# A two-layer block on one core: modulation chunks in a buffer of their own, branch squares summed on VectorE, shift rows placed later

## The diff under test

The sixteen modulation chunks get a single slot outside the ring, in memory that the convolution left free, first filled when the state-space branch is done; the ring of four then holds gate and branch weights alone, two rounds ahead. VectorE takes the modulation chunks at other points of a round: before the branch products and after them. The branch squares move to round 0: VectorE sums four of them into one tile, and TensorE sums each of the two tiles over partitions with one matmul in round 1 in place of eight. The inverse roots are formed in rounds 1 and 2 and the tiles are split in rounds 2 and 3. The first modulation sum on TensorE stands after round 3 and no longer inside round 4; the attention branch is split before the silu of z; the router's shift rows come after two output tiles and no longer before the first. The diff, cut to its core:

```diff
-        for which in range(2):
-            for b in range(4):
-                j = 4 * which + b
-                plan_mix(f"gate{j}", w_in, C_G + 1024 * which + 256 * b)
-                plan_ada(1 + j // 4, 2 * j % DK)
-                plan_mix(f"branch{j}", io["w_ssm_o" if which else "w_attn_o"][0], 256 * b)
-                plan_ada(1 + j // 4, (2 * j + 1) % DK)
-        for j in range(4):
-            plan_mix(f"out{j}", io["w_out"][0], 256 * j)
+        def plan_pair(j):
+
+            if j < 8:
+                plan_mix(f"gate{j}", w_in, C_G + 256 * j)
+                plan_mix(f"branch{j}", io["w_ssm_o" if j >= 4 else "w_attn_o"][0], 256 * (j % 4))
+            else:
+                for i in range(2):
+                    plan_mix(f"out{2 * (j - 8) + i}", io["w_out"][0], 256 * (2 * (j - 8) + i))
+
+        plan_pair(0)
+        plan_pair(1)
+        for j in range(8):
+            for i in (2 * j, 2 * j + 1):
+                plan_ada(1 + i // DK, i % DK)
+            plan_pair(j + 2)
...
-        slots, in_slot = [], [[] for _ in range(RING)]
+        slots, in_slot = [], [[] for _ in range(RING + 1)]
+        n_ring = n_dense - n_early - len(ada_chunks)
         for i in range(len(chunks)):
-            if i < n_early:
+            if i in ada_chunks:
+                slot = RING
+            elif i < n_early:
                 slot = i % RING
-            elif i < n_dense or i >= n_main:
-                slot = (i - (n_early if i < n_dense else n_main)) % LATE_RING
-            else:
+            elif i < n_dense:
+                slot = (i - n_early - sum(a < i for a in ada_chunks)) % LATE_RING
+            elif i < n_main:
                 slot = (i - n_dense) % RING
                 if slot < LATE_RING:
-                    slot = (slot + n_dense - n_early) % LATE_RING
+                    slot = (slot + n_ring) % LATE_RING
+            else:
+                slot = (i - n_main) % LATE_RING
             slots.append((slot, in_slot[slot][-1] if in_slot[slot] else None, 16 * (len(in_slot[slot]) + 1)))
             in_slot[slot].append(i)
 
+
+        ADA_AT = 12 * T + 96
+        slot_in = [S[f"ring{i}"] for i in range(RING)] + [S["narrow_in"]]
+        ADA_LEFT = 64
+
+        def slot_landed(i):
+            slot, _, landed = slots[i]
+            return slot_in[slot], landed + (ADA_LEFT if slot == RING else 0)
+
         def slot_view(slot):
+            if slot == RING:
+                return work[:, ADA_AT:ADA_AT + SLOT]
             return ring[:, slot, :] if slot < LATE_RING else work[:, ROOM - (RING - slot) * SLOT:ROOM - (RING - slot - 1) * SLOT]
 
...
+                if i == ada_chunks[0]:
+                    sp.wait_ge(S["y"], 2 * TT)
                 if i in (n_dense + LATE_RING, n_dense + LATE_RING + 1):
                     sp.wait_ge(S["dense"], DENSE["out"] + DK)
                 dst = slot_view(slot)[:, 0:k * n].rearrange("p (k n) -> p k n", k=k)
-                sp.dma_start(dst, src).then_inc(S[f"ring{slot}"], 16)
+                sp.dma_start(dst, src).then_inc(slot_in[slot], 16)
...
+        y_total = Again(S["ki_mean"], 1)
+
+        y_squares = [work[:, at - T:at] for at in (oT_hi_at, oT_hi_at - T)]
...
-                if j == 4:
-                    pe_modulation(pe, 1, ada)
                 if j == 1:
                     for g in range(SG):
-                        bank = psum[2 + g]
-                        for i in range(4):
-                            pe_square(pe, SQ["ssd"] + 4 * g + i, ones, bank, start=i == 0, stop=i == 3)
+                        pe.wait_ge(S["sq_mm"], SQ["ssd"] + 4 * g + 4)
+                        pe.matmul(psum[2 + g][:, :], ones, y_squares[g], start=True, stop=True).then_inc(y_total.sem, 1)
                 for i in range(2):
                     if j < 4:
                         pe_split_dense(pe, 2 * j + 1, i, oT_hi, oT_lo, o_low if j == 0 and i == 0 else None)
                     else:
                         pe_split_dense(pe, 2 * j + 1, i, yT_hi, yT_lo, y_low if j == 4 and i == 0 else None)
+                if j == 3:
+                    pe_modulation(pe, 1, ada)
             pe_modulation(pe, 2, ada)
-            pe.wait_ge(S["mix"], 16)
-            pe_router_rows(pe)
             for tile in range(DK):
                 pe_split_dense(pe, 16 + tile // 2, tile % 2, mixedT_hi, mixedT_lo, mixed_low if tile == 0 else None)
+                if tile == 1:
+                    pe_router_rows(pe)
                 if tile:
                     pe_router_tile(pe, tile - 1)
             pe_router_sums(pe)
             pe_router_tile(pe, DK - 1)
 
         def act_mix(act):
+            act.wait_ge(S["y_mm"], 2 * TT)
+            for tile in range(4):
+                act.activation(oT_hi[:, tile, :], oT[:, tile, :], ACT.Copy, scale=1.0).then_inc(o_up.sem, 1)
+            act_mix_upper(act, 1)
             for tile in range(DK):
                 act.wait_ge(S["z"], tile + 1)
                 act.activation(zT[:, tile, :], zT[:, tile, :], ACT.Silu).then_inc(S["zs"], 1)
-            act.wait_ge(S["y"], 2 * TT)
-            for tile in range(4):
-                act.activation(oT_hi[:, tile, :], oT[:, tile, :], ACT.Copy, scale=1.0).then_inc(o_up.sem, 1)
             for j in range(8):
                 gv = gate_buf[j % 2]
-                act_mix_upper(act, 2 * j + 1)
+                if j:
+                    act_mix_upper(act, 2 * j + 1)
                 if j >= 2:
                     act.wait_ge(S["mix"], 2 * j - 2)
+                else:
+                    act.wait_ge(S["y"], 2 * TT)
                 for i in range(2):
                     d = DENSE["mix"] + 4 * j + i
                     act.wait_ge(S["dense"], d + 1)
                     act.activation(gv[:, i, :], psum[6 + d % 2][:, :], ACT.Sigmoid).then_inc(S["gate"], 1)
                 act_mix_upper(act, 2 * j + 2)
-                if j == 1:
-                    act.wait_ge(S["yz"], DK)
-                    for g in range(SG):
-                        for i in range(4):
-                            act_square(act, SQ["ssd"] + 4 * g + i, yT[:, 4 * g + i, :])
-                        act_rsqrt(act, RS["ssd"] + g)
-                if j == 2:
+                if j == 0:
                     for tile in range(DK):
+                        act.wait_ge(S["yz"], tile + 1)
+                        act_square(act, SQ["ssd"] + tile, yT[:, tile, :])
+                if j in (1, 2):
+                    act_rsqrt(act, RS["ssd"] + j - 1)
+                if j in (2, 3):
+                    for tile in range(4 * (j - 2), 4 * (j - 2) + 4):
                         act.wait_ge(S["yT"], tile + 1)
                         act.activation(yT_hi[:, tile, :], yT[:, tile, :], ACT.Copy, scale=1.0).then_inc(y_up.sem, 1)
             for tile in range(DK):
...
                 act.activation(mixedT_hi[:, tile, :], mixedT[:, tile, :], ACT.Copy, scale=1.0).then_inc(mixed_up.sem, 1)
             act_router_load(act)
             act.wait_ge(S["sh_dup"], 4)
-            for q in range(2):
-                act.wait_ge(S["sh_turn"], q + 1)
-                act.activation(sh_row[:, 512 * q:512 * q + 512], psum[3 + q][:, :], ACT.Copy, scale=1.0).then_inc(S["sh_row"], 1)
             for tile in range(DK):
                 if tile % 2 == 0 and tile < DK - 2:
                     act_mix_upper(act, 17 + tile // 2)
                 act.wait_ge(S["x1"], tile + 1)
                 act_square(act, SQ["x1"] + tile, xT[:, tile, :])
                 act.activation(hT[:, tile, :], xT[:, tile, :], ACT.Copy, scale=gain_f[:, tile:tile + 1]).then_inc(S["hf"], 1)
+                if tile == 1:
+                    for q in range(2):
+                        act.wait_ge(S["sh_turn"], q + 1)
+                        act.activation(sh_row[:, 512 * q:512 * q + 512], psum[3 + q][:, :], ACT.Copy, scale=1.0
+                                       ).then_inc(S["sh_row"], 1)
                 if tile:
                     act_router_tile(act, tile - 1)
 
...
             dve.tensor_tensor(mixedT_lo[:, tile, :], mixedT[:, tile, :], mixedT_hi[:, tile, :].bitcast(F32), ALU.subtract
                               ).then_inc(mixed_low.sem, 1)
 
+        def dve_branch_squares(dve, n):
+            g, i = divmod(n, 4)
+            dve.wait_ge(S["sq"], SQ["ssd"] + n + 1)
+            now = sq[:, (SQ["ssd"] + n) % 2, :]
+            if i == 0:
+                dve.tensor_copy(y_squares[g], now).then_inc(S["sq_mm"], 1)
+            else:
+                dve.wait_ge(S["sq_mm"], SQ["ssd"] + n)
+                dve.tensor_tensor(y_squares[g], y_squares[g], now, ALU.add).then_inc(S["sq_mm"], 1)
+
         def dve_mix(dve):
+            for tile in range(4):
+                dve.wait_ge(*o_up.at(tile + 1))
+                dve.tensor_tensor(oT_lo[:, tile, :], oT[:, tile, :], oT_hi[:, tile, :].bitcast(F32), ALU.subtract
+                                  ).then_inc(o_low.sem, 1)
+            dve_mix_lower(dve, 1)
             for tile in range(DK):
```

(56 more changed lines are left out.)

## The computation

```python
def first_block(...):
    mod = cond @ w_ada[l] + b_ada[l]
    sh_m, sc_m, g_m, sh_f, sc_f, g_f = jnp.split(mod[:, None, :], 6, axis=-1)
    ...
    y_attn = _dsa_attention(...) @ w_attn_o[l]
    y_ssd = _mamba2_ssd(...) @ w_ssm_o[l]
    g_attn, g_ssd = jnp.split(gate_logits, 2, axis=-1)      # gate_logits: columns of h @ w_in
    mixed = jax.nn.sigmoid(g_attn) * y_attn + jax.nn.sigmoid(g_ssd) * y_ssd
    x = x + g_m * (mixed @ w_out[l])
    h = _rms(x, norm_ffn[l]) * (1.0 + sc_f) + sh_f
    x = x + g_f * _moe(h, w_router[l], b_router[l], ...)

def _mamba2_ssd(...):                                       # its end
    ...
    y = y.reshape(Bsz, L, SSM_INNER) * jax.nn.silu(z)
    yg = y.reshape(Bsz, L, SSM_GROUPS, SSM_INNER // SSM_GROUPS)
    yg = yg * lax.rsqrt(jnp.mean(yg * yg, axis=-1, keepdims=True) + EPS)
    return yg.reshape(Bsz, L, SSM_INNER) * norm_w
```

## Where the time went without the edit

| what | before |
|---|---|
| median of three runs | 2813.85 us (2812.36 to 2815.66) |
| the profiled execution's own time / its span | 2808.49 us / 2806.5 us |
| PE busy, DVE busy, ACT busy | 2545.7 us (91%), 1835.8 us (65%), 1381.0 us (49%) |
| granted clock of TensorE, mean over the span | 0.949 |
| mixing stage, 540 to 740 us: PE busy | 173.7 of 200 us |
| 740 to 760 us: PE busy, granted clock | 12.12 of 20 us, 0.59 |
| one multiply-add of a modulation chunk on DVE (128x2048) | 2.35 us |
| one 128x512 square, product or sum on DVE or ACT | 0.62 to 0.75 us |
| ACT waiting for weights to land (w_ssm_o, w_in, w_attn_o), 560 to 920 us | 35.7, 27.4, 12.5 us |

### One profiled run, no edit

One profiled execution on the slowest core, in us unless ns is written; L12 is line 12 of the kernel. 1 busy time (PEld: TensorE's weight loads), 2 busy tenths in 40 slices (PEclk: granted clock), 3 DMA queues, 4 the chain that ended last, 5 costly groups with the idle time before them and its releaser, 6 DMA issues. The chain is left out here.

```text
span 2806.5 us, 29200 instructions
## 1 busy us (share of the span) xinstructions
PE 2545.7 (91%) x10958; PEld 1880.9 (67%) x10958; DVE 1835.8 (65%) x2572; ACT 1381.0 (49%) x1893; POOL 108.7 (4%) x52
## 2 busy tenths in 40 slices
PE   5998779979878999999999999999979999989877
PEld 3443335547766777777777777777759978767656
DVE  5348854654447888888888888888963356546653
ACT  3432232331235666676666667666744442335552
POOL 0000000000001000000000000000140000000000
PEclk8988979989888999999999999999989999999988
DMA  7210010234446999999999999999972232322220
GB/s 239 89 60 0 15 45 30 66 114 168 134 141 229 357 363 357 361 358 360 359 366 356 355 366 360 362 355 365 414 284 84 92 119 76 90 83 75 64 57 30
DMA packets 207908, 575.44 MB, mean 205 GB/s; under 512 B 14825, under 2 KB 126569, under 8 KB 172497
## 3 DMA queue, kind: packets, MB, share of 16 engines
q1 hardware_dynamic: 187504, 516.56, 50.2%
q10 hardware_dynamic: 13344, 31.77, 3.0%
q0 software_dynamic: 6912, 25.17, 2.8%
HBM read 552.99 MB, written 20.47 MB: 204 GB/s over the span
## 5 line engine op out<-in xcount | busy, mean ns | idle before, releaser
L1924 DVE TENSOR_TENSOR rounded_ring<-ring,rounded 128x1024 fp32r<-128x1024 f32 x448 | 522.5, 1220 | 28.1 <-ACT rounded L1918 23.7
L1815 PE MATMUL bank<-rounded 128*128 128x512 f32 x1408 | 456.1, 405 | 2.9 <-ACT rounded L1918 2.9
L1918 ACT ACTIVATE rounded<-ring 128x1024 fp32r<-128x1024 f32 x448 | 439.0, 1061 | 2.3 <-DMA ring<-in_w_dn 2.2
L1817 PE MATMUL bank<-rounded 128*128 128x512 f32 x1408 | 435.8, 391 | 0.0
L1815 PEld LDWEIGHTS bank<-rounded 128*128 128x128 f32 x1408 | 260.8, 189 | 78.8 <-issue 19.3
L1817 PEld LDWEIGHTS bank<-rounded 128*128 128x128 f32 x1408 | 265.5, 189 | 57.2
L1924 DVE TENSOR_TENSOR rounded_end<-work,rounded 128x1024 fp32r<-128x1024 f32 x256 | 296.2, 1220 | 0.1
L1820 PE MATMUL bank<-rounded_ring,rounded 128*128 128x512 f32 x896 | 277.4, 391 | 3.2 <-DVE rounded_ring L1924 3.2
L139 PE MATMUL bank<-h_hi,w_hi 128*128 128x512 f32 x576 | 239.1, 415 | 30.4 <-DVE y_lo L3030 13.7
L1918 ACT ACTIVATE rounded<-work 128x1024 fp32r<-128x1024 f32 x256 | 250.0, 1059 | 2.6 <-DMA work<-in_w_dn 2.6
L139 PE MATMUL bank<-h_hi,w_lo 128*128 128x512 f32 x576 | 227.8, 396 | 0.0
(11 more groups left out here) (390 smaller groups left out, 3946.5 us busy)
## 6 DMA issues: line engine op xcount, KB each, us to landing
ring<-in_w_gu SPq DMA_DIRECT2D x192, 1024.0 KB, 6.7
work<-in_w_gu SPq DMA_DIRECT2D x64, 1024.0 KB, 5.8
work<-in_w_dn SPq DMA_DIRECT2D x64, 1024.0 KB, 6.7
ring<-in_w_dn SPq DMA_DIRECT2D x64, 1024.0 KB, 7.1
ring<-in_a_w_in SPq DMA_DIRECT2D x24, 1024.0 KB, 5.2
ring<-in_w_ada SPq DMA_DIRECT2D x22, 1024.0 KB, 6.7
ring<-in_w_in SPq DMA_DIRECT2D x20, 1024.0 KB, 5.2
expert_rows<-work ACTq DMA_DIRECT2D x31, 512.0 KB, 7.1
```

The lines of the kernel that those rows point to most:

```text
L1815: pe.matmul(bank[:, :], lo, w_hi[:, n * 512:(n + 1) * 512], start=first, stop=False)
L1817: pe.matmul(bank[:, :], hi, w_hi[:, n * 512:(n + 1) * 512], start=False, stop=False)
L1918: act.activation(e_w_hi[h % E_HALVES], w, ACT.Copy).then_inc(S["e_hi"], 1)
L1924: dve.tensor_tensor(w_lo, w, e_w_hi[h % E_HALVES].bitcast(F32), ALU.subtract).then_inc(S["e_lo"], 1)
```

## A guess before measuring

TensorE was taken to set the time in the mixing stage, waiting for weights, squares and modulation. Savings of 35 us less 17 us of new waits gave 18 us, so 2795 us, range 2780 to 2809.

## Timing with the edit

New time over old: 0.9896, so faster.

| | before | after |
|---|---|---|
| median of the four timed runs | 2814.3 us | 2784.52 us |
| lowest to highest | 2812.36 to 2815.66 us | 2783.56 to 2787.03 us |
| time / span of the profiled execution | 2808.49 / 2806.5 us | 2783.56 / 2781.8 us |

The ratio is 0.9896, with a 95% interval of 0.9879 to 0.9913: faster by 29.8 us, 1.0% (24.5 to 34.1 us). The profiled spans differ by 24.7 us. The profiled execution of before was quicker than the four timed ones, so about 5 us of the difference between the medians can't be located in a trace.

A forecast was written before the change was run, and what follows sets the result against it.

The forecast's parts named there:

- the end of the stage: Between last branch tile and first output tile: about 12 us of the 20 go, 4 come back as matmuls, 8 saved.
- The squares: Between round 1's gate and branch: two matmuls replace sixteen, so about 22 us of the 23.7 us hole go.
- Weights against VectorE: Gates fetched a round earlier take some 5 us off rounds 1 to 3; TensorE's new waits on VectorE cost about 17.

## Review

### Why the prediction was right, and where a size was off

The prediction was 2795 us, 18 us less than before, with a range of 2780 to 2809; measured were 2784.52 us against 2814.3. The direction and the mechanism were right. The term for the end of the stage was too small, and two others were too small as well but cancelled.

**The main cause** is that two holes of TensorE in the mixing stage closed. Between the gate of round 1 and its branch TensorE had stood 23.7 us at the branch squares, and stands there 1.2 us. Between the last branch tile and the first output tile 19.9 us passed, and 3.3 us pass now. That is 39.1 us; 14.3 us came back in the rest of the stage, and from its first gate matmul to the last addition into x 24.7 us are left (280.6 to 255.9 us), which the span of the profiled execution shows to its end (2806.5 to 2781.8 us). The experiments bear out both, net of what each hole gives back elsewhere: putting the squares back on the new kernel cost 14.0 us by the medians and 9.4 us within those marks, and changing only the end of the stage in the old kernel gave 15.5 us by the medians and 10.9 us within them.

**The squares: right.** The prediction took out 22 us for the sums of eight squares that become two sums (it read the sixteen records of them as sixteen sums); 22.5 us went. Not all of that is owed to the move: with the squares put back on the new kernel the hole was 15.7 us and not 23.7, as the weights ahead of the squares had landed by then and the sums ran at a higher granted clock (0.89 against 0.64).

**Weights against VectorE: right in sum, by luck.** It gave 5 us to gates fetched a round earlier and took 17 us for VectorE's waits on a single slot, 12 us net. Outside the two holes the rounds became 11.9 us longer (gate 0 to the end of gate 1 by 4.4 us, branch 1 to the end of branch 7 by 7.5 us). By TensorE's waits in the rounds, for the lower parts of weights and for banks, both terms were some 9 us too small: 14.6 us of old waits went, and 26.1 us of new ones came. These errors cancelled. The cause of the new waits is the named one, VectorE. Waits of DVE in 533 to 660 us, before and after:

```profile
DVE rounded_ring L1342 <- ACT rounded_middle L1332: 34.2, 5, 13.0
```

```profile
DVE work L555 <- DMA work<-in_w_ada: 19.1, 4, 7.0
...
DVE rounded_ring L1370 <- ACT rounded_middle L1360: 5.7, 3, 4.2
```

VectorE's wait for weights behind ScalarE fell from 34.2 to 5.7 us, and a wait of 19.1 us for modulation chunks took part of its place, at points where TensorE stood behind it: 6.7 us ahead of the gates of round 1, and 7.2 and 11.4 us ahead of the branches of rounds 2 and 3. The longest wait for a chunk, 7.0 us, had two parts: VectorE was done with the chunk before it at 600.87 us, but SyncE issued the next one only at 604.34, behind weights whose own slot came free later, and then it took 7.2 us to land. With the inverse root put ahead of the chunk in rounds 1 and 2 the kernel took 2770.53 us, 14.0 us less, about as much as had been given back. So it was mostly the order on VectorE that cost, and not the added work. The Trainium skill, DMA: Bandwidth & Descriptors, Rules for kernel authors, says to issue a transfer early, compute, and wait for its semaphore late; this run agrees, as the two chunks were worth those 14.0 us when they were waited for behind the root and no longer ahead of it. The slot itself was worth little: with the chunks back in the ring of weights the kernel took 2789.8 us, 5.3 us more.

**The end of the stage: mis-sized.** This is the term that was off. The prediction saved 8 us there, 12 of the gap less 4 for shift rows that move. It took the 7 us of the last modulation for fixed, and counted only the wait and the shift rows ahead of the output. The marks show 16.5 us of the gap gone and 2.4 us back, 14.1 us net. Three stretches of the gap before, then the gap after; the columns are the stretch, its length, busy time (and records) of PE, PEld, DVE, ACT and POOL, granted clock, DMA share, GB/s.

```profile
740.30:747.00 6.70, 0.05 (x1) 0.00 (x0) 6.63 (x9) 1.26 (x2) 0.00 (x0) 0.75 0.59 176
747.00:754.00 7.00, 6.93 (x32) 6.90 (x32) 1.22 (x3) 0.00 (x0) 0.00 (x0) 0.50 0.47 152
754.00:760.20 6.20, 5.04 (x25) 5.02 (x25) 1.78 (x14) 3.08 (x4) 0.00 (x0) 0.50 0.00 0
```

```profile
729.40:732.70 3.30, 3.30 (x33) 3.30 (x31) 2.68 (x4) 0.99 (x2) 0.00 (x0) 1.00 0.61 186
```

**What stays open.** The medians differ by 29.8 us, and the stretch from the first gate matmul to the last addition by 24.7 us. The other 5 us are within the scatter of the kernel before: its profiled execution took 2808.49 us, 5.8 us under the median of the four timed ones, and eight more, timed beside the experiments, ran from 2807.24 to 2816.51 us. With the squares put back the medians show 14.0 us and that stretch 9.4 us. There 2.3 us lie ahead of the first gate matmul, which begins at 535.85 us in that trace and at 533.57 us in the new kernel, although the two programs are the same up to there; so single traces alone can be off by that much. Not tested is round 0: the 6.7 us wait ahead of the gates of round 1 stands in the new kernel and, with 6.3 to 7.1 us, in the three variants of it that were run, and none of them takes it out or puts the split of the attention branch back behind the silu.

### What to carry to other kernels

When work is moved out of a hole of the engine that sets the time, ask at once which engine takes it and what it waits for in order: over a third of what the two holes gave came back, most of it as waits, and one swap on VectorE, the wait for a transfer behind the root and no longer ahead of it, took another 14.0 us off. A sum that comes out can hide two terms that are both wrong, here by some 9 us each; compare the terms, too. A short wait ahead of a run of small matmuls is worth more than its length when the clock falls in it: behind 6.7 us of wait the small matmuls took 7.0 us, and without it 3.6 and 4.8 us. A buffer of its own for a stream is worth what the stream had blocked, here 5 to 7 us, and a single one brings its own landing wait with it.

### What the runs showed of the hardware that was not expected

The last modulation, the same 32 records of one column each, took 6.99 us behind a pause of 6.7 us, and 4.75 us and 3.63 us without one. The granted clock was 0.50 in the first, 0.76 over the second (the old kernel with only its end changed) and 1.00 in the third. A pause is not needed for the clock to fall. In the second it fell although TensorE was busy for 4.71 of the 4.80 us and had not paused ahead of them. In the new kernel it fell too, but only behind the modulation, among the first output matmuls, with TensorE busy throughout. The two stretches, with the columns of the stretches above:

```profile
739.30:744.10 4.80, 4.71 (x33) 4.62 (x32) 4.76 (x9) 0.00 (x0) 0.00 (x0) 0.76 0.78 242
```

```profile
733.20:736.50 3.30, 3.30 (x10) 2.54 (x9) 2.60 (x14) 2.00 (x2) 0.00 (x0) 0.50 0.47 117
```

So the kernels differ in when the clock falls and in how long it stays low: some 20 us in the kernel before (743.7 to 764.1 us), some 7 us in the old kernel with its end changed, and under 4 us in the new one. What makes it fall without a pause is open.

The median landing of a transfer can mix two states. The page before put the 22 chunks of one tensor in one group, at 6.7 us. In the page after the buffers differ, and the six chunks of the start that stand alone have 13.1 us, while the group of the sixteen later ones and two of the start has 5.1 us.
